# Eight early modulation chunks move from the recurrent stage to the feed-forward block, and from TensorE products to VectorE products

### Which function is being tuned?

```python
# first block
x = x + rms_norm(merged @ w_o, norm_mix_post)          # merged: attention and recurrent mixer, gated
h = rms_norm(x, norm_ffn_pre)
f = (silu(h @ w_ffn_gate) * (h @ w_ffn_up)) @ w_ffn_down   # 1024 -> 2816 -> 1024, 256 tokens
x = x + rms_norm(f, norm_ffn_post)
# second block
mod = silu(c) @ w_ada + b_ada                          # one row; 1024 -> 6144
sh1, sc1, g1, sh2, sc2, g2 = split(mod, 6)
h = rms_norm(x) * (1 + sc1) + sh1
...
x = x + g1 * mix
h = rms_norm(x) * (1 + sc2) + sh2
x = x + g2 * hier_moe(h, ...)
```

### Which lines change?

The eight early chunks leave the ring and the recurrent stage. Each is now loaded in two halves of 1 MB (four of eight row blocks each) into the place of the normalized input of the feed-forward block, which is not read any more once its transposes are done. SyncE issues them behind the loads of feed-forward slices 3 to 10, and waits for the half before to be used. VectorE multiplies each of the eight row blocks by its column of silu(c) and accumulates in place, four blocks for each feed-forward row tile (`ada_products`); TensorE only sums the result over partitions, with the matrix of -1, and the bias step subtracts instead of adding. The four-part paced loads go, the gate weights follow the ring directly, and two dummy products stand where the first chunk stood in attention. With `ADA_DVE = ADA_EARLY`, `ada_part` and the ScalarE copies of early chunks are not used.

```diff
-    o += [("o", 0), ("o", 1)] + ada_banks(0) + [("o", 2), ("o", 3)]
+    o += [("o", p) for p in range(PAIRS)]
...
-    o += [("ff", m) for m in range(KF)]
+    for f in range(KF):
+        t = f // 2 - 1
+        o += [("ff", f)] + ([("as", ADA_EARLY[t - 1])] if f % 2 and 0 < t <= len(ADA_EARLY) else [])
...
+ADA_DVE = ADA_EARLY
...
+        modp = {c: junk[:, 512 * (c % 2):512 * (c % 2) + 512] for c in ADA_EARLY + ADA_LATE}
+        ada_half = B("xn1").rearrange("p (k c) -> p k c", k=KD // 2)
...
-        for c in ADA_EARLY:
-            modulation(c)
...
# SyncE, behind the load of a feed-forward slice
+                if key[0] == "ff" and 3 <= key[1] < 3 + len(ADA_EARLY):
+                    c = ADA_EARLY[key[1] - 3]
+                    src = cols(A["w_ada_2"][0], c * 512, c * 512 + 512)
+                    if key[1] == 3:
+                        drained(sp, ("hT", 1, 3))
+                    elif ADA_EARLY[key[1] - 4] in ADA_DVE:
+                        sp.wait_ge(S("ada_acc"), ADA_DVE.index(ADA_EARLY[key[1] - 4]) + 1)
...
+                    sp.dma_start(ada_half, src[:, 0:4, :]).then_inc(S("half_full"), 16)
+                    sp.wait_ge(S("half_used"), key[1] - 2)
+                    sp.dma_start(ada_half, src[:, 4:8, :]).then_inc(S("half_full"), 16)
...
# TensorE
             def ada_sum(c):
 
-                drained(pe, ("ad", c))
+                one = K("thirty_second")
+                if c in ADA_DVE:
+                    one = K("neg_ones")
+                    pe.wait_ge(S("ada_acc"), ADA_DVE.index(c) + 1)
...
                 if p == 2:
-                    ada(0)
+                    keep_busy(write(pe, ("o", p)), 2)
...
-            ada(1)
...
-                ada(lv + 1)
...
-            ada(LEVELS + 1)
...
-            ada(LEVELS + 2)
...
                 last.then_inc(*full(("ff", f)))
+                t = f // 2 - 1
+                if f % 2 and 0 < t <= len(ADA_EARLY):
+                    ada_sum(ADA_EARLY[t - 1])
...
# VectorE
-            ada_sum(ADA_EARLY[0])
...
-                ada_sum(ADA_EARLY[lv])
...
+            def ada_products(t, part):
+                c, acc = ADA_EARLY[t], modp[ADA_EARLY[t]]
+                dve.wait_ge(S("half_full"), 16 * (2 * t + part + 1))
+                if part:
+                    dve.wait_ge(S("half_used"), t + 1)
+                for j in range(4):
+                    k = 4 * part + j
+                    if k == 0:
+                        ins = V.tensor_scalar(acc, ada_half[:, j, :], csil[:, k:k + 1], None, ALU.mult)
+                    else:
+                        ins = V.scalar_tensor_tensor(acc, ada_half[:, j, :], csil[:, k:k + 1], acc, ALU.mult, ALU.add)
+                    if j < 3:
+                        link(ins)
+                    else:
+                        ins.then_inc(S("ada_acc") if part else S("half_used"), 1)
...
                 V.tensor_tensor(fT[:, f, :], sil[:, f % 2, :], ps[:, SEQ:2 * SEQ], ALU.mult).then_inc(*free(("ff", f)))
+                if 0 <= f // 2 - 1 < len(ADA_EARLY) and ADA_EARLY[f // 2 - 1] in ADA_DVE:
+                    ada_products(f // 2 - 1, f % 2)
                 if f % 2:
                     low_parts(N_FF + f // 2 + 3)
+                if f % 2 and 0 < f // 2 - 1 <= len(ADA_EARLY):
+                    ada_sum(ADA_EARLY[f // 2 - 2])
```

More of the change, by code:

```diff
@@ L165 @@
 PARCOL, PARBLOCK = par_columns()
-def ada_banks(turn):
-    return ([("as", ADA_EARLY[turn - 1])] if turn else []) + ([("ad", ADA_EARLY[turn])] if turn < len(ADA_EARLY) else [])
 def plan_banks():
@@ L186, in plan_banks @@
     o += [("tok", 1, a) for a in range(4)]
-    o += [("o", 0), ("o", 1)] + ada_banks(0) + [("o", 2), ("o", 3)]
+    o += [("o", p) for p in range(PAIRS)]
     both = [(i, q) for i in range(NT) for q in range(2)]
-    o += [("g", i, q, e) for i, q in both for e in range(2)] + ada_banks(1)
+    o += [("g", i, q, e) for i, q in both for e in range(2)]
     o += [("n", i, q) for i, q in both]
     for lv in range(1, LEVELS):
-        o += [("x", i, lv, q) for i, q in both] + ada_banks(lv + 1)
+        o += [("x", i, lv, q) for i, q in both]
         for i, q in both:
             o += ([("d", i, lv, q)] if lv < LEVELS - 1 else []) + [("dt", i, lv, q)]
-    o += [("w1", i, q) for i, q in both] + ada_banks(LEVELS + 1)
-    o += [("u", i, q) for i, q in both] + ada_banks(LEVELS + 2)
+    o += [("w1", i, q) for i, q in both]
+    o += [("u", i, q) for i, q in both]
     o += [("ry", 0, c) for c in range(2)] + [("psi", 0), ("psi", 1), ("phi", 1)]
@@ L205, in plan_banks @@
     o += [("hT", 1, kk) for kk in range(4)]
-    o += [("ff", m) for m in range(KF)]
+    for f in range(KF):
+        t = f // 2 - 1
+        o += [("ff", f)] + ([("as", ADA_EARLY[t - 1])] if f % 2 and 0 < t <= len(ADA_EARLY) else [])
+        o += [("ad", ADA_EARLY[t])] if f % 2 == 0 and 0 <= t < len(ADA_EARLY) and ADA_EARLY[t] not in ADA_DVE else []
     o += [("dn", i, n) for n in range(2) for i in range(NT)]
@@ L248 @@
     ("zb", NT * HEADS * P, TOKENS, WKV),
-    ("modp", 2 * 512, TOKENS, GATES), ("gm", NT * HEADS * 4 * CH, WKV, WKV), ("dd", NT * HEADS * CH, WKV, WKV),
+    ("gm", NT * HEADS * 4 * CH, WKV, WKV), ("dd", NT * HEADS * CH, WKV, WKV),
     ("ddT", NT * HEADS * CH, WKV, WKV), ("xx", NT * HEADS * CH, WKV, WKV), ("up", NT * HEADS * DH, WKV, WKV),
@@ L292 @@
     "g1": 25600, "lw": 25600, "gtmp": 26112, "g2": 26624, "lvlf": 26624, "junk": 27648, "bon": 27648, "fin": 27648,
-    "osb": 28672, "kk": 28672, "fpost": 28672, "ysq": 28672, "one": 28672, "acT": 29184, "modp": 29696, "xn1": 29696,
+    "osb": 28672, "kk": 28672, "fpost": 28672, "ysq": 28672, "one": 28672, "acT": 29184, "xn1": 29696,
     "xn2": 29696, "ew2_4": 30208, "kT": 30720, "tk": 20480, "orw": 30720, "ry": 31232, "sil": 31744, "cb": 32256,
@@ L393, in build @@
         btok, ktok = B("btok", NT), B("ktok", NT)
-        modp = {c: (junk[:, 512 * (c % 2):512 * (c % 2) + 512] if c in ADA_LATE else B("modp", 2)[:, c % 2])
-                for c in ADA_EARLY + ADA_LATE}
+        modp = {c: junk[:, 512 * (c % 2):512 * (c % 2) + 512] for c in ADA_EARLY + ADA_LATE}
+        ada_half = B("xn1").rearrange("p (k c) -> p k c", k=KD // 2)
         gm, dd, ddT, xx, up, tk = (B(n, NT, HEADS) for n in ("gm", "dd", "ddT", "xx", "up", "tk"))
@@ L505, in build @@
         SLOTS, loads = {}, [0] * RING
[L507 to L515, removed]
         for n, (key, parts, last) in enumerate(W):
-            loads[n % RING] += 16 * (4 if key in PACED else len(parts))
+            loads[n % RING] += 16 * len(parts)
             SLOTS[key] = (n % RING, loads[n % RING])
@@ L618, in _ @@
                     sp.dma_start(B("lvlf"), A["levels"]).then_inc(S("lvl_in"), 16)
-                if key == ("ada", 3):
+                if key == ("gate", 2):
                     bcast(dtb, A["dt_bias_2"][0], "router_in")
@@ L631, in _ @@
                     dst = ring[:, r, c0:c0 + k * w].rearrange("p (k c) -> p k c", k=k)
[L632 to L636, removed]
-                    else:
-                        sp.dma_start(dst, src).then_inc(slot_full[r], 16)
-                if key == ("ada", 0):
+                    sp.dma_start(dst, src).then_inc(slot_full[r], 16)
+                if key[0] == "ff" and 3 <= key[1] < 3 + len(ADA_EARLY):
[5 more added lines that the diff above has]
+                        sp.wait_ge(S("ada_acc"), ADA_DVE.index(ADA_EARLY[key[1] - 4]) + 1)
+                    else:
+                        filled(sp, ("ad", ADA_EARLY[key[1] - 4]))
+                    sp.dma_start(ada_half, src[:, 0:4, :]).then_inc(S("half_full"), 16)
+                    sp.wait_ge(S("half_used"), key[1] - 2)
+                    sp.dma_start(ada_half, src[:, 4:8, :]).then_inc(S("half_full"), 16)
+                if key == ("gate", 1):
                     sp.wait_ge(S("bk_bar"), 1)
@@ L900, in ada_sum @@
             def ada_sum(c):
-                drained(pe, ("ad", c))
+                one = K("thirty_second")
[3 more added lines that the diff above has]
+                else:
+                    drained(pe, ("ad", c))
                 ps = write(pe, ("as", c))
@@ L906, in ada_sum @@
                     for k in range(KD):
-                        last = mm(ps[o:o + 64, k:k + 1], modp[c][:, 64 * k:64 * k + 64], K("thirty_second")[:, 0:1],
+                        last = mm(ps[o:o + 64, k:k + 1], modp[c][:, 64 * k:64 * k + 64], one[:, 0:1],
                                   start=True, stop=True)
@@ L910, in ada_sum, with ada_part @@
                     for j in range(4):
-                        last = mm(ps[:, j:j + 1], modp[c][:, j * P:(j + 1) * P], K("thirty_second")[:, 0:1],
+                        last = mm(ps[:, j:j + 1], modp[c][:, j * P:(j + 1) * P], one[:, 0:1],
                                   start=True, stop=True)
                 else:
-                    last = mm(ps[:, 0:512], K("thirty_second"), modp[c], start=True, stop=True)
```

(57 more changed lines are left out.)

### Where does the old version spend its time?

The page is one execution under the profiler, slowest core; times in us unless marked ns, Lnnn a source line. Parts: engine busy times, 40 slices in busy tenths (PEclk is TensorE's granted clock), DMA queues, the critical chain, the costliest instruction groups (busy, mean ns, idle before and its releaser), DMA issues.

```text
span 1132.1 us, 17911 instructions
## 1 busy us (share of the span) xinstructions
PE 1058.2 (93%) x7545; PEld 720.2 (64%) x7545; DVE 461.8 (41%) x698; ACT 354.1 (31%) x508; POOL 39.5 (3%) x32
## 2 busy tenths in 40 slices
PE   5999999999999999999999999999899989898986
PEld 4997877799789999877986453444244433242432
DVE  4784244367655353557648351222122212121212
ACT  4752322364454343455543220111011111010102
POOL 0001310001000101000000000000000000000000
PEclk9999999999999999999989999999999999999999
DMA  9444377434545655463465869999999999999994
GB/s 318 147 174 159 135 236 238 139 145 173 187 130 183 190 186 186 186 219 130 167 224 209 363 257 421 419 419 421 420 421 421 420 421 421 421 420 421 420 420 191
DMA packets 95445, 316.31 MB, mean 279 GB/s; under 512 B 8262, under 2 KB 33174, under 8 KB 70678
## 3 DMA queue, kind: packets, MB, share of 16 engines
q1 hardware_dynamic: 94342, 312.70, 72.1%
q10 hardware_dynamic: 1040, 2.69, 0.7%
HBM read 314.32 MB, written 1.05 MB: 279 GB/s over the span
## 4 chain that ended last, share of the span: by engine, by line
PE 72%; DMA 21%; DVE 4%; ACT 2%; issue 1%; SPq 0%; POOL 0%; DVEq 0%; ACTq 0%
DMA arena<-in_w 20%; PE bank L1474 11%; PE bank L767 11%; PE bank L769 11%; PE bank L768 11%; PE bank L1498 4%; PE bank L753 4%; PE bank L1018 3%; PE bank L933 2%; PE bank L1454 1%; PE bank L967 1%; PE bank L744 1%; PE bank L1511 1%; PE bank L714 1%; DVE arena L2560 1%
## 5 line engine op out<-in xcount | busy, mean ns | idle before, releaser
L1474 PE MATMUL bank<-ring,hT 128*64 128x512 f32 x512 | 227.0, 595 | 29.8 <-DMA arena<-in_w 28.6
L1474 PE MATMUL bank<-arena,hT 128*64 128x512 f32 x512 | 227.0, 595 | 0.0
L769 PE MATMUL bank<-h_high,ring_low 128*128 128x256 f32 x688 | 193.8, 282 | 0.0
L1474 PEld LDWEIGHTS bank<-ring,hT 128*64 128x64 f32 x512 | 67.8, 137 | 182.2 <-issue 130.2
L558 DVE TENSOR_TENSOR ring_low<-ring,hi_high 128x2048 fp32r<-128x2048 f32 (+2 forms) x58 | 126.0, 2218 | 100.8 <-ACT hi_high L1645 100.8
L767 PE MATMUL bank<-h_high,hi_high 128*128 128x256 f32 x528 | 148.1, 280 | 0.0
L768 PE MATMUL bank<-h_low,hi_high 128*128 128x256 f32 x528 | 147.5, 279 | 0.0
L1645 ACT ACTIVATE hi_high<-ring 128x2048 fp32r<-128x2048 f32 (+2 forms) x58 | 104.5, 1854 | 92.0 <-DMA ring<-in_w_ffn_up 33.9
L769 PEld LDWEIGHTS bank<-h_high,ring_low 128*128 128x128 f32 x688 | 130.8, 190 | 0.0
L1498 PE MATMUL bank<-arena 128*64 128x512 f32 x384 | 113.3, 595 | 7.1 <-DVE hT L2772 6.7
L2778 DVE TENSOR_TENSOR arena<-arena,bank 128x512 f32<-128x512 f32 x16 | 17.4, 1084 | 231.0 <-ACT arena L2002 231.0
(11 more groups left out here) (401 smaller groups left out, 1706.7 us busy)
## 6 DMA issues: line engine op xcount, KB each, us to landing
arena<-in_w SPq DMA_DIRECT2D x112, 1024.0 KB, 23.0
ring<-in_w SPq DMA_DIRECT2D x80, 1024.0 KB, 20.5
ring<-in_w_in SPq DMA_DIRECT2D x12, 2048.0 KB, 7.8
ring<-in_w_ada SPq DMA_DIRECT2D x7, 2048.0 KB, 8.2
ring<-in_w_ffn_gate SPq DMA_DIRECT2D x11, 1024.0 KB, 5.5
ring<-in_w_ffn_up SPq DMA_DIRECT2D x11, 1024.0 KB, 8.2
ring<-in_w_ada SPq DMA_DIRECT2D x20, 512.0 KB, 5.0
ring<-in_w_ffn_down SPq DMA_DIRECT2D x5, 2048.0 KB, 7.9
```

The costliest lines, as they stand in the source:

```text
L769: return mm(ps, a[1], b[0], start=False, stop=stop)
L1474: last = mm(both(6 + half, x), hg[:, k, (2 * q + x) * CAP:(2 * q + x + 1) * CAP], w13s[x][k // 4][:, k % 4, half * EF:(half + 1) * EF], st ...
```

### How fast was the old version?

| what | value |
|---|---|
| time, median of 3 runs | 1135.08 us (1134.55 to 1142.41) |
| the profiled execution's own time, and its span | 1133.99 us, 1132.1 us |
| TensorE matmul busy | 1058.2 us (93%) |
| VectorE busy | 461.8 us (41%) |
| ScalarE busy | 354.1 us (31%) |
| GpSimd busy | 39.5 us (3%) |
| chain that ended last: TensorE, DMA, VectorE, ScalarE | 72%, 21%, 4%, 2% |
| moved to and from memory | 316.31 MB, mean 279 GB/s |
| mean granted TensorE clock | 0.991 |

### Did it help?

Slower: a run takes 4.4% more time than it did.

The kernel takes 1188.32 us after the change (1182.07 to 1188.68, 4 runs) against 1134.82 us before: a ratio of 1.044, with a 95% interval of 1.039 to 1.050. It is slower by some 53 us, where 10 us less were forecast.

What follows compares the result with a forecast made beforehand. TensorE was taken to set the pace in the recurrent stage and to be full in the feed-forward block. 1135 - 18 (recurrent stage) + 8 (sums) = 1125 us; predicted 1124.8 us, range 1119.5 to 1130.5.

Steps and rivals of the forecast that it cites:

- the right way to slower: Feed-forward block: VectorE waits for each half load, low parts come late, TensorE waits some 3 us in eight pairs: 1149 us; slower 0.05.
- two slices of some 22 us: Feed-forward block: the time taken for two slices, into which 5.6 us of new VectorE products was said to fit.
- The forecast of the 64 products: Feed-forward block: the moved products cost VectorE about 64 x 0.7 = 45 us, estimated from the 128x512 mask.
- the recurrent stage: TensorE sets the pace there; taking the chunks out was expected to bring 18 us off this stage.
- The ceiling of 21.1 us: Recurrent stage: the most that could come off, seven chunks (13.0 us) and eight sums (8.1 us).
- The wait behind the gram products: Recurrent stage: TensorE needs eight VectorE masks, then eight predicated copies; 2 us counted as a new wait.
- the sums: Feed-forward block: the eight sums over partitions return on TensorE's path, adding 8 us.

### Why was the prediction wrong?

**The main cause.** The change makes the feed-forward block wait for a loop (SyncE's issue, the DMA engines, ScalarE, VectorE, SyncE again) that takes 20.8 us for each pair of slices (two row tiles, one weight load of 2 MB), where TensorE alone took 11.3 us. The next weights are issued behind SyncE's wait for the products of a half (1 MB, half of a modulation chunk); those products stand in VectorE's order behind the low part of the weights that were loaded last. So each weight load waits for the load before it, its landing (10.2 us), ScalarE's first high part (1.9 us), VectorE's low part (4.4 us), a slice's product and four chunk products (3.1 us), and SyncE's own issuing (some 1 us). The eight sums on TensorE, each of which waits for a finished chunk, start at 333.89 to 480.50 us, 20.9 us apart on average: seven distances of 20.9 instead of 11.3 us are 67 of the 74 us by which the block's first two products became longer (125.2 to 199.5 us). With the loads and products kept but the waits that couple them taken away, the kernel took 1136.1 us; with only SyncE's two waits for the products put back, 1187.2 us. So these two waits together carry 51 of the 53 us; the loop runs through one of them, the wait for the first half's products.

**What failed: the price of the wait.** The prediction named the right way to slower (VectorE waits in its order, low parts come late, TensorE waits), but put it at 3 us a pair, 24 us in all, left it out of its sum and gave "slower" a chance of 0.05, because weights are prepared three chunks ahead. It came to 68 us, 8.5 us a pair: 1188.3 us against 1120.2 us with the chunks' loads and products left out. A lead covers a delay that comes once. It does not cover a loop that is longer than a pair takes on TensorE: the loop here falls 9.5 us further behind with each pair, and TensorE first stalls at 330.8 us, some 35 us into the block. The Trainium skill (Perfetto Trace Analysis, Optimization Strategy) says that one gap which repeats on the engine that should be full can mean that there is too little memory for the next tile. The trace has such gaps: seven of the eight stalls at the sums are 5.8 to 7.3 us long (48.5 us in all). The halves do share one place, and the buffer plan has no room for a second in this stage. The products' waits for a half to land were not the limit: without them, and with SyncE's waits kept, the time stayed at 1187.2 us. What costs is SyncE's wait for that one place to come free, with unrelated weights in line behind it. Whether a second place or another order of issue would have been enough was not tried.

**What also failed: the length of a pair of slices.** The prediction put the block's new work against "two slices of some 22 us" and found that it fits. A pair lasts half of that: the feed-forward block before has 1034 products in 122.0 us (318 to 440 us), 0.118 us each, and a pair has 96, so 11.3 us. The prediction does not say where its 22 us came from. The page before puts the block's first two products between about 315 us and 557 us, which would be 22 us for each of the eleven pairs; but the products of the down projection begin at 442.59 us. And 96 products of 0.227 us would be 21.8 us, but in pieces of that length stand products twice as wide (the output projections, the down projection). The first product of the down projection in the timeline of the kernel before (start us, us, engine, line), and a piece of the output projections on its chain (start us, us, what):

```profile
442.59 0.39 PE L767 MATMUL bank<-hi_high,f_high 128*128 128x512 f32 x1
```

```profile
289.14 0.23 PE bank L768
```

The listed duration of about 0.28 us is no help either, because these products overlap. The Trainium skill (Perfetto Trace Analysis, Identifying the Most-Contended Engine) warns that busy time of products is no good measure of how near TensorE is to its limit, because pipelined products look smaller in the trace. In this trace it misleads the other way: 0.28 us are listed, with 0.118 us from one to the next. By busy time the work fits even in 11.3 us (VectorE some 5.2 us before and 5.7 us of products for each pair), so the wrong length by itself did not make the kernel slower. It hid that the loop is longer than a pair: in 22 us a loop of 20.8 us would have had room, by this reckoning. The forecast of the 64 products themselves was near: 45.9 us measured against 45.

**What held: the recurrent stage.** TensorE did bound it. 18 us were forecast to come off it, and 23.0 us did. The ceiling of 21.1 us that was summed from the chain's pieces was itself too low, in part because gaps of 1.1 and 0.5 us between those pieces went too; the rest lies in small differences along the stage. The wait behind the gram products was put at 2 us; two gaps of 0.4 and 0.5 us are left there.

**What held: the sums.** They were put at 8 us on TensorE's path in the feed-forward block. With the chunks' loads and products left out and only the sums kept, the kernel took 1120.2 us, 14 us less than before: 23 us from the recurrent stage less some 9 us for the sums (12.40 us a pair against 11.3).

**What stays open.** With the loads and products uncoupled (1136.1 us) the kernel was still 16 us slower than without them (1120.2 us). In the uncoupled run a pair took 14.0 to 15.1 us on the chain, because SyncE waited for halves to land, and the DMA engines were busy 0.87 of the time (340 to 396 us). Whether the DMA engines could deliver the 4 MB of a pair in 12.4 us was not tried. Nor was a placement that keeps the products and takes the weights out from behind them, nor each of SyncE's two waits by itself.

### What carries over to other kernels?

When work moves into a stage that looks idle, find the stage's period first, from where it begins and ends and from its time over its count of instructions, not from one listed duration, and then follow the new work round: what releases the load, what the load stands behind in its queue, and what stands behind it. A wait in an issuing engine's order delays everything behind it, also loads that have nothing to do with the wait; if one of those loads feeds, through in-order engines, the work that the wait is for, the stage runs at the length of that loop once the lead is used up, however idle each engine is.

### What did the runs show of the hardware?

The granted clock of TensorE fell in the stalled block. It had been 1.00 in this block before the change (318 to 440 us) and was 0.84 in 338 to 480 us. In the timeline of the kernel after, TensorE sat idle for 3.10 us before a sum; with products running again, their listed time rises from 0.28 to 0.41 us and the distance from one to the next from 0.12 to 0.21 us; the granted clock in 336.0 to 339.4 us is 0.51, which is the lower of its two levels (2.4 and 1.2 GHz). At 339.59 us the listed time is 0.28 us again. Start us, us, engine, line:

```profile
330.51 0.28 PE L762 MATMUL bank<-h_high,ring_low 128*128 128x256 f32 x1
333.89 1.05 PE L909 MATMUL bank<-con,arena 128*128 128x1 f32 x8 [3.10 <-DVE arena L2338]
...
335.82 0.28 PE L762 MATMUL bank<-h_high,ring_low 128*128 128x256 f32 x1
...
336.89 0.41 PE L762 MATMUL bank<-h_high,ring_low 128*128 128x256 f32 x1
337.11 0.41 PE L760 MATMUL bank<-h_high,hi_high 128*128 128x256 f32 x1
...
339.59 0.28 PE L760 MATMUL bank<-h_high,hi_high 128*128 128x256 f32 x1
```

The same stretch, busy time: PE, PEld, DVE, ACT, POOL, PEclk, DMA share, GB/s.

```profile
336.00:339.40 3.40, 3.40 (x18) 3.40 (x18) 0.73 (x1) 2.67 (x2) 0.00 (x0) 0.51 0.83 299
```

While the loop sets the pace this costs nothing, since TensorE is not in it. Behind the last stall TensorE is on the chain again, and there it does cost: the last sum takes 2.07 us (1.02 us in the run without the chunks' products, at full clock), and the next 18 products take until 486.2 us. That is some 2.6 us more than at the distance of 0.118 us, an estimate from these rows. Chain of the kernel after:

```profile
480.50 2.07 PE bank L912 x2
482.57 0.21 PE bank L760
```

A second thing was the price of sharing. A half of a modulation chunk (1 MB) landed in 5.3 us when it was alone; weights of 2 MB issued right behind such a half landed 10.2 us later, against 7.8 us for the first weights that SyncE issued in this block (308.20 us on the chain), which had no half in front, and a median of 8.2 us for such weights in the kernel before. So 2.0 to 2.4 us of each turn of the loop were paid for the half that stood in front, by this comparison.
